# A two-block transformer kernel: the order of ScalarE and VectorE work around the attention norm and at the start of the convolved feed-forward part

**Profiler page.** The page is one execution under the profiler, slowest core; times in us unless marked ns, Lnnn a source line. Parts: engine busy times, 40 slices in busy tenths (PEclk is TensorE's granted clock), DMA queues, the critical chain, the costliest instruction groups (busy, mean ns, idle before and its releaser), DMA issues.

```text
span 1900.7 us, 38691 instructions
## 1 busy us (share of the span) xinstructions
PE 1869.9 (98%) x15804; PEld 1802.6 (95%) x15804; DVE 1475.0 (78%) x2160; ACT 1105.0 (58%) x1415; POOL 41.8 (2%) x52
## 2 busy tenths in 40 slices
PE   8999999999999999999999999999999999999998
PEld 8999898899999999998988999999889999899998
DVE  6656899898766686568998987566889778879777
ACT  6444667676644464446666765445666556566554
POOL 0000011000000000000110000000000000000000
PEclk9999999999999999999999999999999999999999
DMA  6556699735655545557996356555335554435554
GB/s 250 199 199 248 206 283 287 180 107 157 241 194 187 189 178 204 188 222 221 289 279 171 101 173 229 190 188 189 124 130 202 190 188 175 142 132 192 190 197 144
DMA packets 63310, 368.59 MB, mean 194 GB/s; under 512 B 8417, under 2 KB 8929, under 8 KB 26465
## 3 DMA queue, kind: packets, MB, share of 16 engines
q1 hardware_dynamic: 56144, 341.88, 51.4%
q0 software_dynamic: 6912, 25.17, 7.5%
q10 hardware_dynamic: 144, 0.00, 0.0%
HBM read 359.68 MB, written 1.05 MB: 190 GB/s over the span
## 4 chain that ended last, share of the span: by engine, by line
PE 75%; DVE 13%; DMA 7%; ACT 3%; issue 1%; SPq 1%; DVEq 0%; ACTq 0%
PE bank L461 23%; PE bank L463 23%; PE bank L462 23%; DVE lo L1701 4%; DMA zt<-zt 4%; DVE cv L1967 3%; DMA lo<-in_w 2%; DMA raw<-in_w 1%; ACT hi L1100 1%; PE bank L650 1%; PE bank L677 1%; DVE zt L1930 1%; PE bank L663 1%; PE bank L635 1%; SPq L382 1%
## 5 line engine op out<-in xcount | busy, mean ns | idle before, releaser
L1701 DVE TENSOR_TENSOR lo<-raw,hi 128x2048 fp32r<-128x2048 f32 (+1 forms) x336 | 664.3, 1979 | 180.1 <-ACT hi L1100 179.6
L1100 ACT ACTIVATE hi<-raw 128x2048 fp32r<-128x2048 f32 (+1 forms) x336 | 599.3, 1785 | 102.9 <-PE bank L463 83.6
L461 PE MATMUL bank<-n_hi,hi 128*128 128x256 f32 x2256 | 630.5, 279 | 16.0 <-DVE lo L2002 7.7
L462 PE MATMUL bank<-n_lo,hi 128*128 128x256 f32 x2256 | 624.3, 277 | 0.0
L463 PE MATMUL bank<-n_hi,lo 128*128 128x256 f32 x2256 | 624.2, 277 | 0.0
L461 PEld LDWEIGHTS bank<-n_hi,hi 128*128 128x128 f32 x2256 | 424.8, 188 | 21.2 <-DVE lo L2002 7.7
L462 PEld LDWEIGHTS bank<-n_lo,hi 128*128 128x128 f32 x2256 | 424.7, 188 | 1.3 <-issue 1.0
L463 PEld LDWEIGHTS bank<-n_hi,lo 128*128 128x128 f32 x2256 | 424.6, 188 | 0.0
L461 PE MATMUL bank<-h_hi,hi 128*128 128x256 f32 x1152 | 328.3, 285 | 6.0 <-DMA lo<-in_w 4.1
L463 PE MATMUL bank<-h_hi,lo 128*128 128x256 f32 x1152 | 319.1, 277 | 0.0
L462 PE MATMUL bank<-h_lo,hi 128*128 128x256 f32 x1152 | 319.0, 277 | 0.0
(11 more groups left out here) (280 smaller groups left out, 2314.5 us busy)
## 6 DMA issues: line engine op xcount, KB each, us to landing
raw<-in_w SPq DMA_DIRECT2D x286, 1024.0 KB, 4.8
raw<-in_w SPq DMA_DIRECT2D x53, 512.0 KB, 3.8
lo<-in_w POOLq DMA_DIRECT2D x48, 512.0 KB, 9.2
zt<-zt SPq DMA_DIRECT2D x96, 64.0 KB, 7.3
bv<-in_bv SPq DMA_DIRECT2D x2, 768.0 KB, 6.2
spread<-in_spread SPq DMA_DIRECT2D x2, 768.0 KB, 8.5
x<-in_x SPq DMA_DIRECT2D x4, 256.0 KB, 5.2
out_x<-sq SPq DMA_DIRECT2D x1, 1024.0 KB, 3.9
```

The lines of the kernel that those rows point to most:

```text
L461: mm(out, w_hi, a_hi, start=start, stop=False, skip_group_check=True)
L462: mm(out, w_hi, a_lo, start=False, stop=False, skip_group_check=True)
L1100: fn(hi[:, s, 0:w], raw[:, s, 0:w], ACT.Copy).then_inc(sem["hi"], 1)
L1701: v.tensor_tensor(lo[:, s, 0:w], raw[:, s, 0:w], hi[:, s, 0:w].bitcast(F32), ALU.subtract)\
```

**Starting point.**

- time, median of 3: 1904.81 us (1902.57 to 1918.08)
- the profiled execution: its time, its span: 1902.57 us, 1900.7 us
- TensorE matmuls (PE) busy: 1869.9 us, 98%
- VectorE (DVE) busy: 1475.0 us, 78%
- ScalarE (ACT) busy: 1105.0 us, 58%
- mean granted TensorE clock: 1.000
- chain that ended last: PE 75%, DVE 13%, DMA 7%, ACT 3%
- feed-forward loop of the second block's first layer, 1520 to 1600 us: PE 80.00 of 80.00 us

**Task.**

```python
def second_block(x, ...):
    for l in range(DEPTH):                                  # DEPTH = 2
        h = rmsnorm_2(x, norm1[l])
        p = h @ w_in[l]
        ...
        y_f = fourier_mix(u, w_fourier[l], b_fourier[l])    # fft2, real part, then @ w_f + b_f
        q = rope(rmsnorm_2(q, q_norm[l]))
        k = rope(rmsnorm_2(k, k_norm[l]))
        y_a = windowed_gqa(q, k, v, sink[l])
        mix = jnp.concatenate([rmsnorm_2(y_f, g_fourier_out[l]), rmsnorm_2(y_a, g_attn_out[l])], axis=-1)
        x = x + mix @ w_o[l]

        h = rmsnorm_2(x, norm2[l])
        up = dwconv_centred(h @ w_up[l], conv_w[l], conv_b[l])   # 3 taps along the sequence, plus bias
        gate, val = up[..., :D_FF_2], up[..., D_FF_2:]           # D_FF_2 = 2816
        x = x + (jax.nn.silu(gate) * val) @ w_down[l]
    return x
```

**Change tried.** The sum of the attention squares in the Fourier projection is issued by TensorE before its third slice of the contraction and no longer before its second. ScalarE's load of the square-root table moves from behind the copy of the transposed probabilities to behind the last attention output. VectorE takes the low part of chunk `B_WO0 + 1` before the squares of the Fourier output and no longer after them. At the start of the feed-forward part the pair of tiles that was written out by hand uses the order of the loop's body, which becomes a function, `two_tiles`; for the tiles ahead of it, `split(cb + 4)` comes before the first product and the first `hidden(0)` after the second product.

```diff
@@ pe_program, fourier_project
-                if k == 1:
+                if k == 2:
                     take("asq", 4)
                     mm(bank[3][:, 0:S], ones, ysq[:, 3, :], start=True, stop=False, skip_group_check=True)
@@ act_program, ffn2
             silu2(1)
             cnt.up("pe", 2)
 
-            split(cb + 5)
-            hidden(1)
-            tap0(0, lambda q: col(P2, "conv", 16 + q))
-            split(cb + 6)
-            silu2(0)
-            tap0(1, lambda q: col(P2, "conv", 24 + q))
-            take("half")
-            hidden(0)
-            silu2(1)
-            cnt.up("pe", 3)
-            with act.Fori(0, PAIRS - 4) as i:
-                before = cnt.enter(i, PER_FFN2)
-
-                def at(u):
-                    return lambda q: prm[:, bass.ds(i * 16 + (P2["conv"] + 32 + 8 * u + q), 1)]
-
-                split(cb + 7)
+            def two_tiles(c, at):
                 tap0(0, at(0))
                 hidden(1)
-                split(cb + 8)
+                split(c + 1)
                 silu2(0)
-                split(cb + 9)
+                split(c + 2)
                 tap0(1, at(1))
                 take("half")
                 hidden(0)
                 silu2(1)
                 cnt.up("pe", 3)
+
+            two_tiles(cb + 4, lambda u: lambda q: col(P2, "conv", 16 + 8 * u + q))
+            with act.Fori(0, PAIRS - 4) as i:
+                before = cnt.enter(i, PER_FFN2)
+                split(cb + 7)
+                two_tiles(cb + 7, lambda u: lambda q: prm[:, bass.ds(i * 16 + (P2["conv"] + 32 + 8 * u + q), 1)])
                 cnt.leave(before, PAIRS - 4)
@@ act_program, layer2
             pt_copy(3, 0)
-            load_sqrt()
             take("seq")
             pt_copy(3, 1)
             high_part(f_hi[:, 0:2, :], two(bank[0]), "fhi")
...
             y_out(3)
             take("o")
+            load_sqrt()
             take("astat")
@@ dve_program, ffn2
             split(cb + 3)
             conv3(0, lambda q: col(P2, "conv", q))
             conv3(1, lambda q: col(P2, "conv", 8 + q))
+            split(cb + 4)
             product(0, c3)
-            split(cb + 4)
-            hidden(0)
-            product(1, c3)
-
-            up(6, pe_after(cb + 2), ub[:, 0, :, 1:S + 1])
-            hidden(1)
-            split(cb + 5)
-            conv3(0, lambda q: col(P2, "conv", 16 + q))
-            up(0, pe_after(cb + 3), ub[:, 1, :, 1:S + 1])
-            split(cb + 6)
-            product(0, c3)
-            conv3(1, lambda q: col(P2, "conv", 24 + q))
             product(1, c3)
             hidden(0)
+
+            def two_tiles(c, at, bank0, after0, bank1, after1):
+                up(bank0, after0, ub[:, 0, :, 1:S + 1])
+                if c > cb + 4:
+                    split(c)
+                hidden(1)
+                conv3(0, at(0))
+                split(c + 1)
+                product(0, c3)
+                up(bank1, after1, ub[:, 1, :, 1:S + 1])
+                split(c + 2)
+                conv3(1, at(1))
+                product(1, c3)
+                hidden(0)
+
+            two_tiles(cb + 4, lambda u: lambda q: col(P2, "conv", 16 + 8 * u + q), 6, pe_after(cb + 2), 0, pe_after(cb + 3))
             with v.Fori(0, PAIRS - 4) as i:
                 after0 = pe_after(cb + 5)
                 before = cnt.enter(i, PER_FFN2)
-
-                def at(u):
-                    return lambda q: prm[:, bass.ds(i * 16 + (P2["conv"] + 32 + 8 * u + q), 1)]
-
-                up(1, i * 3 + after0, ub[:, 0, :, 1:S + 1])
-                split(cb + 7)
-                hidden(1)
-                conv3(0, at(0))
-                split(cb + 8)
-                product(0, c3)
-                up(0, i * 3 + (after0 + 1), ub[:, 1, :, 1:S + 1])
-                split(cb + 9)
-                conv3(1, at(1))
-                product(1, c3)
-                hidden(0)
+                two_tiles(cb + 7, lambda u: lambda q: prm[:, bass.ds(i * 16 + (P2["conv"] + 32 + 8 * u + q), 1)],
+                          1, i * 3 + after0, 0, i * 3 + (after0 + 1))
                 cnt.leave(before, PAIRS - 4)
@@ dve_program, layer2
             mix_half(0, ya, "attn_g", 4)
+            split(B_WO0 + 1)
 
             for b in range(2):
                 take("yf")
                 last = v.tensor_tensor(ysq[:, 2 * b:2 * b + 2, :], yf[:, 2 * b:2 * b + 2, :], yf[:, 2 * b:2 * b + 2, :], ALU.mult)
             link(last)
             paired_four(ysq, "fsum")
-            split(B_WO0 + 1)
             split(B_WO0 + 2)
```

**Estimate beforehand.** TensorE was taken to bound both edited places. Waits of 2.2 us a layer at the attention norm and 1.8 at the feed-forward start, over two layers 8 us, on about 1903 us gave 1910.5 us, range 1904 to 1917.

**Outcome.** Run time went up by 0.64%.

| | before | after |
|---|---|---|
| time, median of 8 each | 1908.21 us (1900.04 to 1918.08) | 1925.20 us (1915.23 to 1929.31) |
| ratio | | 1.0064, 95% interval 1.0037 to 1.0093 |
| profiled execution: time, span | 1902.57 us, 1900.7 us | 1912.91 us, 1911.1 us |
| PE, DVE, ACT busy | 1869.9, 1475.0, 1105.0 us | 1879.6, 1475.4, 1104.7 us |
| mean granted clock of the profiled execution | 1.000 | 0.998 |

The change makes the kernel slower: 1908.2 x 0.0064 = 12.2 us by the ratio (7.1 to 17.7), which puts the changed kernel at 1920.4 us. The 31 executions of it that are on record have a median of 1920.1 us, so the eight in the table happen to lie high. The two profiled executions lie near the low end of their spreads and are 10.4 us apart in span. Two executions of the kernel before, at 2765 and 10053 us, are left out of all comparisons.

The account below looks back on a forecast made before the run.

Parts of the forecast that it names:

- Slower, and no gain anywhere: Both edited places: TensorE is full, so nothing to gain and later hand-overs become idle time; faster by over 1% 0.01.
- The waits, 2.2 and 1.8 us a layer: Attention norm: 1.3 us for h_lo plus 0.9 for the squares' sum; feed-forward start: 0.6 first hidden tile, 1.2 next chunk.
- The later load of ScalarE's square-root table costs nothing: Attention norm: the table load moves within idle ScalarE time, so it adds 0 us.
- The loop keeps its order: Feed-forward loop after the first tiles: its order is unchanged, so the forecast gave it no added time.
- The clock was taken as 1.00: Whole kernel: the forecast had no term for time lost to a lower TensorE clock.
- The base of 1903 us: Whole kernel before the change: about 1903 us, where the lower two runs lie, as the start of the sum.

**Why the prediction was wrong.**

**The main cause.** The change gives TensorE, which is busy 98% of the time, later hand-overs in four places, and pays for them more than the waits. The feed-forward part alone costs 9.9 us (ratio 1.0052) with only 3 us of waits. By the traces most of the rest is that the matmuls behind an interruption run at 113.3 or 117.8 ns each, and that the new waits of 0.4 to 0.6 us are the last interruption ahead of some 1300 of them. With nothing reordered and only a 1.75 us instruction added on VectorE, which makes one wait of 0.4 us a layer, the kernel took +9.5 us (ratio 1.0050, 1.0020 to 1.0080); with only the first pair of tiles in the loop's order, which makes one matmul a layer start 0.2 us late, +10.3 us (ratio 1.0054). The attention norm's part alone costs 5.0 us (ratio 1.0026), by the traces mostly from its one moved sum: that alone gave +4.4 us (ratio 1.0023). The two parts sum to 14.9 us, within the interval of the whole (7.1 to 17.7).

**Slower, and no gain anywhere: right.** TensorE was full before, so the order of the other engines had nothing to win. The whole change took 1.0064 times the time.

**The waits, 2.2 and 1.8 us a layer: right in place and nearly in size.** The wait for h_lo, the low part of the attention output after its norm, went from 0.7 to 2.0 us (forecast +1.3), the sum of the Fourier squares was waited for 0.5 us in the first layer and not in the second (forecast 0.9), the first hidden tile 0.4 us, some 0.65 by the start times (forecast 0.6), the next chunk's low part 0.6 us in the first layer and 0.4 in the second, some 0.9 and 0.7 by the start times (forecast 1.2). Start times of the matmuls put 8.5 us in the edited places (forecast 8), 1.7 of them clock.

**The later load of ScalarE's square-root table costs nothing: right.** With the sum moved and the table load left in its old place the wait was 2.1 us, with both moved 2.0.

**"The loop keeps its order", so it costs nothing: this step failed.** The sum stopped at the waits. Over ten traced kernels, with two feed-forward loops each, the loop's 885 matmuls in 100 us fall to 851 in 6 of 12 loops that follow an added interruption (a wait of 0.4 to 0.7 us, or a matmul that starts 0.2 us late), and in none of 8 that don't: 5.9 us each, 5.9 us on average over the two layers of an execution. The profiled execution of the changed kernel happens to have both loops at 113.3 ns, so the comparison of the two traces alone would have hidden it: its 10.4 us are waits and clock, the median is further away.

**The clock was taken as 1.00: this step failed too.** It is 1.000 in the trace before. Behind the lengthened h_lo wait a stretch of 3.4 us at 0.50 stands in the second layer, 1.7 us; a wait made longer still (3.4 us, with the attention squares summed before the fourth slice) brought it in both layers, and the kernel took +11.2 us (ratio 1.0059) where its added waits sum to 5.4. With the attention norm's part alone the mean clock was 0.9979, over 35 executions of the kernel before beside it 0.9993: 2.7 us. For the whole change the size is less sure: the 31 executions on record have a mean of 0.9984, and the kernel before has 0.9987 to 0.9993, by the set.

**The base of 1903 us was too low.** It took the lower two of three executions as the kernel's own time. Over 8 executions the kernel before has a median of 1908.2, and its spread (1900 to 1918) is no disturbance to be cut off: the two spacings occur in stretches that no edit touches too (583 matmuls at the slower one in the first 1300 us of its own trace, 857 to 4958 in the other nine). So of the 14.7 us between forecast 1910.5 and measured 1925.2, 5 are the base, 4 the ratio (12.2 for 8), and the other 5 luck of the draw: the eight executions lie that far above what the ratio gives, and above the median of all 31, 1920.1 us. Even that median lies outside the range to 1917.

What stays open: what decides the spacing after an interruption. With only the first tiles reordered, waits of the same length (0.38 us) left the slower one in the first layer and the faster one in the second. The counts are small, and each kernel has one trace against eight or more timed executions, so that the slower spacing carries the timed difference is read from the traces and not measured in the timed executions. In all stretches behind a wait of one instruction, in six traces, 33 of 114 were slow; at that share the feed-forward part would take 3 us of waits and 3.4 of spacing, a little under its interval (6.9 to 12.8), and at the half of its loops 3 and 5.9.

**What to carry to other kernels.**

On an engine that is 98% busy, price a new wait not by its length alone but by what it stands ahead of: a 0.4 us wait before 1300 matmuls cost about 5 us here (9.5 us for two, 3.8 to 15.3). Let the hand-overs ahead of a long dense stretch have slack, even where a tidier order of instructions is to be had. And when single executions spread by 1%, compare start times of the same instruction in two traces and the count per 100 us; a total, or one trace, doesn't show where it comes from.

**What the hardware showed that was not expected.**

TensorE, at granted clock 1.00 and with no idle time, runs the same weight-load and matmul pairs (128x128 by 256 columns) at one of two spacings, 113.3 or 117.8 ns, 4% apart (885 or 851 in 100 us; durations 276 or 281 ns). In the loops it is constant from one interruption to the next. In six traces (the kernel before, the changed kernel, its two parts and the two places of the sum) 33 of 114 stretches behind a wait of one instruction were slow; of those behind the pair of sum matmuls at L523 and L524, 2 of 36, but of those behind the pair at L613, 25 of 84. Such matmuls are no reset: in the kernel that had a pair of them added, the pair was entered and left at 117.8 ns twice.

The Trainium skill, in "TensorE: Matmul & The Clock Gate", section "Back-to-back issue gap", gives N / 2.4 + 2.5 ns for the gap of isolated matmuls at full clock. By that an estimate for 256 columns is 109.2 ns, and both spacings measured here are above it. For streams of weight load and matmul pairs, which these are, the same section has 81 ns at 128 columns and 131 ns at 512; 113.3 and 117.8 ns at 256 lie between the two.

The granted clock halved (0.50, 1.2 GHz) for 3.4 us behind TensorE stretches that were busy only 2.22 of 4.20, 0.69 of 4.00 and 0.62 of 3.70 us, and in the changed kernel this came behind the wait of 2.0 us in one layer and not in the other of the same execution. The Trainium skill's same page, section "What's actually happening", says that the array gets either its full clock or half of it, by how busy it has recently been; the traces agree, no third value occurs.
